# Another order of the value and gate units, a ring that opens place by place, and a refitted side sequence, in an 8-core hybrid encoder step

## The chip, the cores and the metric

The kernel runs on the 8 NeuronCores of one Trainium2 chip (two dies of four cores), one program on all of them, with no exchange between cores. The metric is device time in microseconds (us) of the slowest core; less is better.

## The reference

One layer of a streaming encoder. 512 prompt frames and 8 streams of 16 frames are normalised and projected by `w_in` (2048 x 4104); an mLSTM group (4 heads, keys of 128, values of 256) and an S5 state-space group read the same projection; both go through `w_out`, and a SwiGLU block of width 5632 follows. Everything is f32.

```
hm = rmsnorm(x, g_pre_mix);  proj = hm @ w_in          # q,k | v | og | gates | u
qk = silu(causal_conv(proj[:, :1024]))                 # 4 taps
num, den = mLSTM(q, k, v, li, lf)                      # scores * exp(decay) @ v, state c, n, m
out_a = rmsnorm_heads(num / den) * sigmoid(og)
y = S5(u): s_t = lam * s_{t-1} + B u_t;  y_t = C s_t + d * u_t
z = gelu(y);  out_b = z * sigmoid(z @ w_glu + b_glu)
x = x + rmsnorm(concat(out_a, out_b) @ w_out)
hf = rmsnorm(x, g_pre_ffn)
x = x + rmsnorm((silu(hf @ w_gate) * (hf @ w_up)) @ w_down)
```

## The kernel before

Each core has 64 prompt rows of its own and one stream of 16 rows, 80 rows in all, and for keys, values and `u` all 512 prompt rows up to its own. All weights go through every core as **units** of 1 MB: 128 partitions of 2048 f32. SyncE (the queue SP) loads unit n into a raw place. ScalarE rounds it to `hi` (L1164, two halves), VectorE writes the remainder `raw - hi` over the raw data (`lo`, L1569, two halves), and TensorE multiplies three pairs of parts (hi,hi), (hi,lo), (lo,hi). A semaphore `unit_done` counts TensorE's finished units.

Units by number: 0 to 3 keys, 4 to 11 the S5 input `u`, 12 to 31 values, queries and output gate (from `w_in`), 32 to 35 `w_glu`, 36 to 51 `w_out`, 52 to 183 the FFN. Up to unit 31 the loads go round three raw places and two `hi` places. From unit 32 on they go round a large ring (`RAW3` = 13 places, four of them joining late), which lies over the small ring and over `xt_hi`, the transposed input that units 0 to 31 read.

A value unit ("v") takes 48 matmuls for four row tiles (L691) and 8 for the stream (L701). A query ("q") or gate ("o") unit takes 12 (L672). Value half 0 is v0 to v3 (units 12 to 18), half 1 is v4 to v7. Gate half 0 is o0 to o3 and half 1 o4 to o7; unit o(j) of a half reads tiles 4j to 4j+3 of `xt_hi` alone. The order is the list `VO_ORDER`. In it before, units 20 to 31 are v4, o0, o1, v5, o2, o3, v6, o4, o5, v7, o6, o7.

Between the tiles TensorE does **side tasks**: small matmuls of S5 and mLSTM, strictly one after another by `SIDE_TURN`, each (but scores) followed by a copy on ScalarE or a product on VectorE. `SIDE[(n, t)]` places a task after tile t of unit n; t = 4 is the end of the unit. VectorE's and ScalarE's programs are written out by hand, so that `lo(n)`, the convolutions of two query heads (`convolve(H + 2)`, `convolve(H + 3)`) and `own_steps(a, b)` (steps a to b-1 of the S5 recurrence over half of the pairs, four chained products and sums each, wide to step 7 and narrow from step 8) run in exactly the order of the text. GpSimd does the other pairs.

Unit 31 and step 15 done, TensorE starts the S5 outputs (L978), here called **the y step**; behind it come the mLSTM numerators, `w_glu`, `w_out`, a norm, and the FFN.

```
                if RAW1 <= n < U_GLU:
                    sp.wait_ge(unit_done, n - RAW1 + 1)
                elif U_GLU <= n < U_GLU + len(RAW3_AFTER):
                    sp.wait_ge(unit_done, RAW3_AFTER[n - U_GLU])
```

Of the kernel before, what the change touches and what calls it, by code (L numbers as in the profile page):

```python
# [52 lines left out]
U_K, U_S5, U_V = 0, 4, 12  # L53
U_GLU, U_OUT, U_FFN = 32, 36, 52
# [19 lines left out]
RAW1, HI1, RAW3, HI3 = 3, 2, 13, 3  # L74


RAW3_PLACE = [2, 0, RAW1, 1] + list(range(RAW1 + 1, RAW3 - 4))
RAW3_AFTER = [U_GLU - 2, U_GLU - 1, U_GLU - 1] + [U_GLU] * (RAW3 - 6)


RAW3_JOIN = {U_GLU + 13: RAW3 - 3, U_FFN + 11: RAW3 - 2, U_FFN + 20: RAW3 - 1}
# [3 lines left out]


VO_ORDER = [("v", 0), ("q", 0), ("v", 1), ("q", 1), ("v", 2), ("q", 2), ("v", 3), ("q", 3),
            ("v", 4), ("o", 0), ("o", 1), ("v", 5), ("o", 2), ("o", 3), ("v", 6), ("o", 4), ("o", 5),
            ("v", 7), ("o", 6), ("o", 7)]

OUT_TILES = list(range(8, KT)) + list(range(8))
OUT_BANK = [0, 1, 6, 7]
# [21 lines left out]
    (16, 1): [("matrices", 0)], (16, 3): [("inputs", 0)], (16, 4): [("inputs", 1)], (17, 4): [("inputs", 2)],  # L114
    (18, 0): [("inputs", 3)], (18, 1): [("matrices", 1)], (18, 3): [("inputs", 4)], (18, 4): [("inputs", 5)],
    (19, 4): [("inputs", 6)], (20, 0): [("inputs", 7)], (20, 1): [("queries", 0)],
    (23, 3): [("tail", 0)], (23, 4): [("tail", 1)], (24, 4): [("keys", 0)], (26, 1): [("exps", 0)],
    (26, 3): [("scores", 0)], (29, 0): [("scores", 1)], (29, 1): [("stream", 0)]}
SIDE_TURN = {task: i + 1 for i, task in enumerate(task for slot in sorted(SIDE) for task in SIDE[slot])}
TURN_K = {(4, 2): 0, (4, 4): 1, (5, 1): 2, (5, 3): 3}  # L120
RQ = T - TQ
# [52 lines left out]
def build(nc, a, o):  # L174
# [8 lines left out]
    def at(name, shape, offset, dtype=F32):  # L183
        offset = int(offset)
        assert offset + int(np.prod(shape[1:])) * 4 <= M + 92 * KB, name
        return nc.alloc_sbuf_tensor_at(name, shape, dtype, offset=base + offset)
# [41 lines left out]

    raw3_at = [RING + 8 * KB * place for place in RAW3_PLACE] + [M + (9.5 + 8 * HI3) * KB, XT + 48 * KB, M + 53 * KB, M + 61 * KB]
    raw3 = [at(f"raw3_{s}", [P, UNIT], place) for s, place in enumerate(raw3_at)]  # L230
# [124 lines left out]
    with ExitStack() as ctx:  # L355
# [187 lines left out]
        def _(sp):  # L543
            def load(n):

                src, k = unit_source(n)
# [5 lines that stand above are left out]
                    if n == U_GLU + len(RAW3_AFTER) - 1:  # L552

                        sp.wait_ge(y_done, BLOCKS)
                        sp.wait_ge(c0_turned, 1)
                elif n in RAW3_JOIN and n < U_FFN:

                    sp.wait_ge(ob_ready, 2)
                    sp.wait_ge(unit_done, U_OUT)
                elif n in RAW3_JOIN:  # L560

                    sp.wait_ge(cp_done, 2)
                    sp.wait_ge(cs_done, 1)
                    if n == U_FFN + 20:
                        sp.wait_ge(rows_stored, 32)
                        sp.wait_ge(out_stored, 16 * OUT_SMALL)
                elif n >= U_GLU:
                    sp.wait_ge(unit_done, RAW3_BEFORE[n] + 1)
                sp.dma_start(as_unit(raw_of(n)[:, 0:512 * banks_of(n)], k), src).then_inc(raw_loaded(n), 16)
# [37 lines left out]
            for g in range(2):  # L607
                sp.dma_start((r_li, r_lf)[g][:], gate_dram[g]).then_inc(gates_loaded, 16)
            sp.dma_start(r_pad[:], a["pad_rows"]).then_inc(gates_loaded, 16)
            for n in range(U_S5 + 6, U_FFN + 12):  # L610
                load(n)
            sp.wait_ge(mix_normed, 4)
            sp.dma_start(g_post[:], a["g_post_ffn"].broadcast_to((TO, D))).then_inc(g_last_loaded, 16)
# [530 lines left out]
        def _(act):  # L1144
# [27 lines left out]
            for stage, t in PIPE:  # L1172
                n = ROWS[t]
# [181 lines left out]
            def side_copies(n, t):  # L1355
                for task in SIDE.get((n, t), ()):
                    kind, i = task
                    if kind == "scores":
                        continue
                    act.wait_ge(side_done, SIDE_TURN[task])  # L1360
                    m = SIDE_COPY[kind](i)
                    if m is not None:
                        m.then_inc(side_evac, 1)
                    if task == ("tail", 1):
                        act.wait_ge(side_evac, SIDE_TURN[task])
                        for r, name in enumerate(("conv_p", "conv_s")):
                            act.dma_start(o[name], tail_out[32 + HIST * r:32 + HIST * (r + 1), :]
                                          ).then_inc(rows_stored, 16)
                if (n, t) in TURN_K:
                    conv_fill(TURN_K[n, t]).then_inc(conv_filled, 1)  # L1370
# [26 lines left out]
            for i, (kind, u) in enumerate(VO_ORDER):  # L1397
                n = U_V + i
                c, j = divmod(u, 4)

                def value_evac(t):

                    first = 0 if t < PT else 2 * DSEQ
                    place = (t + 1) % TT if c == 0 else t
                    act.activation(va[c][0:ROWS[t], place, :, 0:DV],
                                   psum[first:first + ROWS[t], V_BANK[t], :].rearrange("p (h v) -> p h v", h=2),
                                   ACT.Copy).then_inc(v_stored, 1)

                if (kind, j) == ("v", 3):
                    act.wait_ge(ones_ready, 1) if c else act.wait_ge(bdiag_ready, 4)  # L1410
                for t in range(PT):
                    if (kind, j) == ("v", 3):
                        act.wait_ge(v_tile, PT * c + t + 1)
                        value_evac(t)
                    side_copies(n, t)
                if (kind, j) == ("v", 3):
                    act.wait_ge(unit_done, n + 1)
                    value_evac(PT)
                if (kind, j) == ("q", 3):
                    act.wait_ge(unit_done, n + 1)  # L1420
                    act.activation(q_row[:], psum[0:RQ, 7, :], ACT.Copy).then_inc(q_evac, 1)
                side_copies(n, PT)
                if n + 2 < U_GLU:
                    hi(n + 2)
                if n == U_V + 10:
                    query_copies_again()

            act.wait_ge(unit_done, U_GLU)
# [128 lines left out]
        def _(dve):  # L1557
# [14 lines left out]
            def lo(n):  # L1572

                lo_half(n, 0)
                lo_half(n, 1)
# [4 lines left out]
            for stage, t in PIPE:  # L1580
                n = ROWS[t]
# [230 lines left out]
            for seg, start in ((slice(0, SEQ), 0.0), (slice(SEQ, T), m0s[:])):  # L1812
                n = seg.stop - seg.start
# [35 lines left out]
            for c in range(2):  # L1849
                m = dve.memset(va[c][:, :, :, DV:VA1].rearrange("p t h o -> p t (h o)"), 1.0)  # L1850
            m.then_inc(ones_ready, 1)
            for n in range(22, 25):
                lo(n)
            convolve(H + 2)
            convolve(H + 3)
            own_steps(2, 3)
            for n in range(25, 28):
                lo(n)
            own_steps(3, 5)
            after_side(dve, "exps")  # L1860
            after(dve.tensor_copy(r_bt[:], dt[:, :, :, OWN - 1]))
            weigh_scores(0)
            own_steps(5, 6)
            for n in range(28, 31):
                lo(n)
            weigh_scores(1)
            own_steps(6, 8)

# [8 lines left out]
            dve.wait_ge(qg_ready, 1)  # L1877
            dve.tensor_copy(r_bt[0:1, 0, 0:1], r_bt[0:1, 0, 0:1]).then_inc(side_evac, 1)
            own_steps(8, 14)
            lo(31)  # L1880
            own_steps(14, 2 * FR)
            for end, col in enumerate((OWN - 1, TO - 1)):
                dve.tensor_copy(fin[:, :, end, first_half], su_a[:, :, first_half, col])
# [406 lines left out]
```

## Time and profile before

| | us |
|---|---|
| median of 3 runs (963.54 to 967.12) | 964.53 |
| the profiled execution's own time | 961.75 |
| span of its slowest core (core 1) | 960.0 |
| spans of all cores | 944.0 to 960.0 |
| TensorE busy on core 1 | 867.6 (90%) |
| VectorE, ScalarE, GpSimd busy | 654.1, 506.2, 242.9 |

The span is from the first to the last instruction of a core; the own time has 1.75 us around it. The profiled execution lies 2.8 us below the median. "PEclk" is the granted TensorE clock, 1.00 being 2.4 GHz and 0.50 being 1.2 GHz. "DMA share" is the mean busy share of the core's 16 DMA engines.

### The profile page before, as it was taken

What the parts mean: (1) busy time and instruction counts of PE and PEld (TensorE: products, weight loads), DVE (VectorE), ACT (ScalarE), POOL (GpSimd) and SP (SyncE); (2) the same over time, 40 slices, a digit from 0 to 9 for tenths busy, and PEclk for the clock granted to TensorE, in tenths of its full rate; (3) what the DMA queues carried; (4) which work ended last, traced back from release to release, by engine and by line L of the source; (5) the groups of instructions that cost most, each with busy time, mean ns of one, the idle gap of its engine ahead of it and who ended that gap; (6) DMA issues with size and microseconds to landing.
All of it is one profiled execution on the core that took longest, in us unless ns stands there. A gap on an engine that the chain in (4) does not pass through costs nothing.

```text
span 960.0 us, 11633 instructions; the slowest of 8 cores (944.0 to 960.0 us)
## 1 busy us (share of the span) xinstructions
PE 867.6 (90%) x4512; PEld 621.8 (65%) x4512; DVE 654.1 (68%) x857; ACT 506.2 (53%) x666; POOL 242.9 (25%) x447
## 2 busy tenths in 40 slices
PE   1499999999989898888899999999999989999895
PEld 1377899889766675656556766566666656655463
DVE  1562577366326977548676698789888888878775
ACT  1542424243223352422775657876777766667663
POOL 0000494218974979881000100000000000000001
PEclk9899999999999998989999889999999999999988
DMA  9974227642152334875999989999999999999991
GB/s 142 180 83 135 45 44 69 65 59 75 44 88 89 88 118 124 133 113 150 329 344 305 341 272 338 342 345 331 339 343 344 322 346 344 328 335 340 335 363 44
DMA packets 56545, 205.80 MB, mean 214 GB/s; under 512 B 16041, under 2 KB 16245, under 8 KB 39642
## 3 DMA queue, kind: packets, MB, share of 16 engines
q1 hardware_dynamic: 55246, 199.84, 72.7%
q0 software_dynamic: 1056, 4.13, 1.6%
q10 hardware_dynamic: 188, 1.09, 0.3%
q8 instruction: 35, 0.57, 0.2%
q14 instruction: 20, 0.16, 0.1%
HBM read 203.23 MB, written 1.82 MB: 214 GB/s over the span
## 4 chain that ended last, share of the span: by engine, by line
PE 63%; DMA 12%; DVE 11%; SPq 7%; ACT 5%; issue 2%; POOL 0%; POOLq 0%; ACTq 0%; DVEq 0%
PE psum L658 36%; PE psum L691 16%; DMA raw<-in_w_in 7%; SPq L572 5%; PE psum L672 4%; DVE lo L1569 4%; DMA raw<-in_w_up 3%; DMA raw<-in_w_gate 2%; ACT hi L1164 2%; SPq L575 1%; PE psum L701 1%; DVE ud_lo L1706 1%; PE psum L746 1%; PE psum L737 1%; PE psum L755 1%
## 5 line engine op out<-in xcount | busy, mean ns | idle before, releaser
L1569 DVE TENSOR_TENSOR lo<-raw,hi 128x1024 fp32r<-128x1024 f32 (+1 forms) x384 | 443.1, 1197 | 209.5 <-ACT hi L1164 208.5
L1164 ACT ACTIVATE hi<-raw 128x1024 fp32r<-128x1024 f32 (+1 forms) x384 | 371.1, 1016 | 220.7 <-PE psum L658 93.7
L691 PE MATMUL psum<-hi,xt_hi 128*128 128x512 f32 x320 | 136.3, 426 | 23.2 <-DVE lo L1569 14.3
L658 PE MATMUL psum<-hi,ht_hi 128*80 128x512 f32 x352 | 139.8, 397 | 6.8 <-ACT hid L1539 3.5
L658 PE MATMUL psum<-lo,ht_hi 128*80 128x512 f32 x352 | 138.8, 394 | 0.0
L658 PE MATMUL psum<-hi,ht_lo 128*80 128x512 f32 x352 | 138.7, 394 | 0.0
L691 PE MATMUL psum<-hi,xt_lo 128*128 128x512 f32 x320 | 130.6, 408 | 0.0
L691 PE MATMUL psum<-lo,xt_hi 128*128 128x512 f32 x320 | 129.3, 404 | 0.0
L2241 POOL TENSOR_TENSOR xres<-xres,mix 80x512 f32<-80x512 f32 x3 | 4.2, 1403 | 393.6 <-DVE mix L2065 393.6
L691 PEld LDWEIGHTS psum<-hi,xt_hi 128*128 128x128 f32 x320 | 78.1, 244 | 36.9 <-DVE lo L1569 11.0
L691 PEld LDWEIGHTS psum<-lo,xt_hi 128*128 128x128 f32 x320 | 77.9, 243 | 9.0
L691 PEld LDWEIGHTS psum<-hi,xt_lo 128*128 128x128 f32 x320 | 78.3, 245 | 7.5
L658 PEld LDWEIGHTS psum<-hi,ht_hi 128*80 128x80 f32 x352 | 52.3, 149 | 41.1 <-DVE lo L1569 6.8
L658 PE MATMUL psum<-hi,h_hi 128*80 128x512 f32 x176 | 71.0, 403 | 3.1 <-DVE h_lo L2037 3.1
L658 PEld LDWEIGHTS psum<-lo,ht_hi 128*80 128x80 f32 x352 | 52.4, 149 | 29.4 <-issue 0.5
L658 PE MATMUL psum<-lo,h_hi 128*80 128x512 f32 x176 | 70.8, 402 | 0.0
L658 PE MATMUL psum<-hi,h_lo 128*80 128x512 f32 x176 | 70.8, 402 | 0.0
L658 PEld LDWEIGHTS psum<-hi,ht_lo 128*80 128x80 f32 x352 | 52.3, 149 | 27.9 <-issue 0.4
L658 PEld LDWEIGHTS psum<-hi,h_hi 128*80 128x80 f32 x176 | 26.8, 152 | 18.5 <-DVE h_lo L2037 3.6
L672 PE MATMUL psum<-hi,xt_hi 128*80 128x512 f32 (+1 forms) x80 | 33.3, 416 | 5.8 <-DVE lo L1569 5.8
L658 PEld LDWEIGHTS psum<-lo,h_hi 128*80 128x80 f32 x176 | 26.8, 152 | 15.2 <-issue 1.2
L658 PEld LDWEIGHTS psum<-hi,h_lo 128*80 128x80 f32 x176 | 26.7, 152 | 15.0 <-issue 1.2
(395 smaller groups left out, 1129.9 us busy)
## 6 DMA issues: line engine op xcount, KB each, us to landing
raw<-in_w_down SPq DMA_DIRECT2D x44, 1024.0 KB, 28.2
raw<-in_w_in SPq DMA_DIRECT2D x32, 1024.0 KB, 9.4
raw<-in_w_gate SPq DMA_DIRECT2D x32, 1024.0 KB, 20.3
raw<-in_w_up SPq DMA_DIRECT2D x32, 1024.0 KB, 19.6
raw<-in_w_out SPq DMA_DIRECT2D x16, 1024.0 KB, 16.4
raw<-in_w_gate SPq DMA_DIRECT2D x16, 768.0 KB, 26.0
raw<-in_w_up SPq DMA_DIRECT2D x16, 768.0 KB, 24.7
xrow<-in_x_rows SPq DMA_DIRECT2D x4, 1024.0 KB, 32.2
```

The source lines that it names most:

```text
L572: sp.dma_start(dst, src).then_inc(small_loaded, 16)
L575: sp.dma_start(xrow[t][0:ROWS[t], :], x_rows[P * t:P * t + ROWS[t], :]).then_inc(rows_loaded[t], 16)
L658: m = pe.matmul(psum[0:TO, banks[c], :], row_tiles[rp][:, tile, :], w[wp][:, 512 * c:512 * (c + 1)], start=(first and wp == 0 and rp == 0) ...
L672: m = pe.matmul(out, rows[rp][:, k0 + k, cols], w[wp][:, 512 * k:512 * (k + 1)], start=(first and k == 0 and wp == 0 and rp == 0), stop=(l ...
L691: m = pe.matmul(psum[:, V_BANK[t], :], rows(rp, 4 * j + k, t), w[wp][:, 512 * k:512 * (k + 1)], start=(j == 0 and k == 0 and wp == 0 and r ...
L701: m = pe.matmul(psum[0:3 * DSEQ, V_BANK[PT], :], xs[:, 2 * j + k // 2, first:first + 3 * DSEQ], w[wp][:, 512 * k:512 * (k + 1)], start=(j ...
L737: m = pe.matmul(psum[:, OWN_BANK[h], 0:HALF], gate_parts[:, GP * k:GP * k + P], xt[rp][:, k, HALF * h:HALF * (h + 1)], start=(k == 0 and r ...
L746: m = pe.transpose(psum[:, r, P * q:P * (q + 1)], bpw[k % 2][:, r, q, :], ident[:])
L755: m = pe.matmul(psum[64 * b:64 * b + 64, 1, STEPS * g:STEPS * (g + 1)], u_row[i // 4][:, first:first + GI, :].rearrange("p i q -> p (i q)" ...
L1164: act.activation(hi_of(n)[:, half], raw_of(n)[:, half], ACT.Copy).then_inc(hi_ready, 1)
L1569: dve.tensor_tensor(lo_of(n)[:, half], raw_of(n)[:, half], hi_of(n)[:, half].bitcast(F32), ALU.subtract).then_inc(lo_ready, 1)
L1706: m = dve.tensor_tensor(ud_lo[k % 2][rows, q, :], u_own[rows, k, :], ud_hi[k % 2][rows, q, :].bitcast(F32), ALU.subtract)
```

## The change

The order of units 20 to 31 becomes v4, o4, v5, o5, v6, o6, v7, o7, o0, o1, o2, o3. `RAW3_PLACE` and `RAW3_AFTER` give the large ring's first ten units other places and earlier counts: unit 32 may be loaded when 29 units are done (before: 30), 33 and 34 at 30 (31), 35 to 37 at 31 (32), 38 to 41 at 32 as before. `EARLY_LOADS` is empty, so the loads stay in order of number. Seven side tasks move up by one to three units, and VectorE's and ScalarE's sequences follow.

```diff
-RAW3_PLACE = [2, 0, RAW1, 1] + list(range(RAW1 + 1, RAW3 - 4))
-RAW3_AFTER = [U_GLU - 2, U_GLU - 1, U_GLU - 1] + [U_GLU] * (RAW3 - 6)
+RAW3_PLACE = [5, 6, 2, 0, 3, 7, 1, 4, 8]
+RAW3_AFTER = [U_GLU - 3, U_GLU - 2, U_GLU - 2, U_GLU - 1, U_GLU - 1, U_GLU - 1] + [U_GLU] * 4
+EARLY_LOADS = {}
...
-            ("v", 4), ("o", 0), ("o", 1), ("v", 5), ("o", 2), ("o", 3), ("v", 6), ("o", 4), ("o", 5),
-            ("v", 7), ("o", 6), ("o", 7)]
+            ("v", 4), ("o", 4), ("v", 5), ("o", 5), ("v", 6), ("o", 6), ("v", 7), ("o", 7),
+            ("o", 0), ("o", 1), ("o", 2), ("o", 3)]
...
-    (23, 3): [("tail", 0)], (23, 4): [("tail", 1)], (24, 4): [("keys", 0)], (26, 1): [("exps", 0)],
-    (26, 3): [("scores", 0)], (29, 0): [("scores", 1)], (29, 1): [("stream", 0)]}
+    (22, 3): [("tail", 0)], (22, 4): [("tail", 1)], (23, 4): [("keys", 0)], (24, 1): [("exps", 0)],
+    (24, 3): [("scores", 0)], (26, 0): [("scores", 1)], (26, 1): [("stream", 0)]}
...
-                if n == U_V + 10:
+                if n == U_V + 9:
                     query_copies_again()
...
-            for n in range(22, 25):
-                lo(n)
+            lo(22)
             convolve(H + 2)
             convolve(H + 3)
             own_steps(2, 3)
-            for n in range(25, 28):
-                lo(n)
+            lo(23)
+            lo(24)
             own_steps(3, 5)
...
             own_steps(5, 6)
-            for n in range(28, 31):
-                lo(n)
+            lo(25)
+            lo(26)
             weigh_scores(1)
...
             own_steps(8, 14)
-            lo(31)
+            for n in range(27, 32):
+                lo(n)
             own_steps(14, 2 * FR)
```

VectorE around the second pair of query convolutions, before (`lo_1`, `lo_2`, `lo_0` are the remainders of units 22, 23 and 24; the first COPY begins `convolve(H + 2)`):

```order
L1850 MEMSET va_127 128x10
L1850 MEMSET va_128 128x10
L1569 TENSOR_TENSOR lo_1_78<-raw_1_75,hi_0_80 128x1024 x2
L1569 TENSOR_TENSOR lo_2_79<-raw_2_76,hi_1_81 128x1024 x2
L1569 TENSOR_TENSOR lo_0_77<-raw_0_74,hi_0_80 128x1024 x2
L1724 COPY conv_tail<-q_in 128x3
L1725 COPY conv_tail<-q_in 128x3
```

And in the changed kernel:

```order
L1855 MEMSET va_127 128x10
L1855 MEMSET va_128 128x10
L1574 TENSOR_TENSOR lo_1_78<-raw_1_75,hi_0_80 128x1024 x2
L1729 COPY conv_tail<-q_in 128x3
L1730 COPY conv_tail<-q_in 128x3
L1731 COPY q_in<-chan 128x3
L1741 TENSOR_SCALAR qq<-q_in,chan 128x64
```

The remainders of units 23 and 24 now stand behind both convolutions and one wide recurrence step.

ScalarE at the same place, before (`hi_0`, `hi_1`, `hi_0`, `hi_1` are units 22 to 25, `q_in` the input copies of the convolutions, `tail_out` the copies of the two "tail" tasks):

```order
L1164 ACTIVATE hi_0_80<-raw_1_75 128x1024 x2
L1164 ACTIVATE hi_1_81<-raw_2_76 128x1024 x2
L1164 ACTIVATE hi_0_80<-raw_0_74 128x1024 x2
L1332 ACTIVATE q_in<-psum 128x68
L1333 ACTIVATE q_in<-psum 128x16
L1319 ACTIVATE qq<-qq 128x80
...
L1319 ACTIVATE qq<-qq 128x80
L1295 ACTIVATE tail_out<-psum 6x512 x2
L1367 DMA out_conv_p<-tail_out 3x1024
L1367 DMA out_conv_s<-tail_out 3x1024
L1164 ACTIVATE hi_1_81<-raw_1_75 128x1024 x2
```

And in the changed kernel:

```order
L1169 ACTIVATE hi_0_80<-raw_1_75 128x1024 x2
L1169 ACTIVATE hi_1_81<-raw_2_76 128x1024 x2
L1337 ACTIVATE q_in<-psum 128x68
L1338 ACTIVATE q_in<-psum 128x16
L1324 ACTIVATE qq<-qq 128x80
...
L1324 ACTIVATE qq<-qq 128x80
L1300 ACTIVATE tail_out<-psum 6x512 x2
L1372 DMA out_conv_p<-tail_out 3x1024
L1372 DMA out_conv_s<-tail_out 3x1024
L1169 ACTIVATE hi_0_80<-raw_0_74 128x1024 x2
```

The convolution copies move ahead of `hi` of unit 24, and that `hi` comes behind the tail copies and their two stores.

VectorE ahead of the y step, before (narrow recurrence steps around the remainder of unit 31, `lo_1`):

```order
L521 TENSOR_TENSOR own_tmp_v_172<-lam_68,su_a 128x32
L522 TENSOR_TENSOR su_a<-su_a,own_tmp_v_172 128x2x16
L1569 TENSOR_TENSOR lo_1_78<-raw_1_75,hi_1_81 128x1024 x2
L519 TENSOR_TENSOR own_tmp_v_172<-lam_68,su_a 128x32
L520 TENSOR_TENSOR su_a<-su_a,own_tmp_v_172 128x2x16
```

And in the changed kernel:

```order
L522 TENSOR_TENSOR own_tmp_v_172<-lam_68,su_a 128x32
L523 TENSOR_TENSOR su_a<-su_a,own_tmp_v_172 128x2x16
L1574 TENSOR_TENSOR lo_0_77<-raw_0_74,hi_1_81 128x1024 x2
L1574 TENSOR_TENSOR lo_1_78<-raw_1_75,hi_0_80 128x1024 x2
L1574 TENSOR_TENSOR lo_2_79<-raw_2_76,hi_1_81 128x1024 x2
L1574 TENSOR_TENSOR lo_0_77<-raw_0_74,hi_0_80 128x1024 x2
L1574 TENSOR_TENSOR lo_1_78<-raw_1_75,hi_1_81 128x1024 x2
L520 TENSOR_TENSOR own_tmp_v_172<-lam_68,su_a 128x32
L521 TENSOR_TENSOR su_a<-su_a,own_tmp_v_172 128x2x16
```

The remainders of all of units 27 to 31 now stand between the same two recurrence steps.

## Rows read from the trace of the kernel before

**Rows 1.** The page: DMA in 40 slices of 24 us.

```profile
DMA  9974227642152334875999989999999999999991
GB/s 142 180 83 135 45 44 69 65 59 75 44 88 89 88 118 124 133 113 150 329 344 305 341 272 338 342 345 331 339 343 344 322 346 344 328 335 340 335 363 44
```

**Rows 2.** Cores: span and mean granted clock.

```profile
core 1: 960.0 us, clock 0.967
...
core 3: 959.8 us, clock 0.961
```

**Rows 3.** The y step on core 1, then core 3: ns min/median/max, first and last start.

```profile
L978 PE MATMUL psum<-su_a,cdiag x104: 232/233/257, 451.3 to 453.2; 128*32 128x80 f32 x104
L978 PE MATMUL psum<-su_a,cdiag x104: 232/233/257, 453.8 to 455.7; 128*32 128x80 f32 x104
```

**Rows 4.** Stretches of core 1: length, engines' busy time, PEclk, DMA share, GB/s.

```profile
424.00:436.00 12.00, 11.12 (x70) 9.14 (x68) 5.28 (x7) 3.09 (x4) 8.82 (x28) 0.82 0.87 133
436.00:443.70 7.70, 7.70 (x35) 5.71 (x34) 7.05 (x23) 1.47 (x4) 0.00 (x0) 1.00 0.01 1
443.70:451.30 7.60, 5.80 (x28) 3.21 (x27) 6.91 (x26) 2.49 (x3) 0.00 (x0) 1.00 0.68 216
```

**Rows 5.** The chain of core 1 in order of time: start, length, what.

```profile
357.24 9.22 DMA raw<-in_w_in
...
368.86 13.12 PE psum L691 x48
...
384.30 8.03 DMA raw<-in_w_in
...
394.79 5.98 PE psum L691 x24
...
412.80 2.78 PE psum L672 x12
415.60 14.26 DMA raw<-in_w_in
...
446.59 2.36 DVE lo L1569 x2
```

**Rows 6.** Core 1 during unit o1: columns as in rows 4.

```profile
362.10:366.60 4.50, 4.44 (x12) 2.15 (x12) 1.55 (x1) 0.11 (x1) 4.03 (x7) 0.66 1.00 216
```

**Rows 7.** VectorE's instructions on core 1: start, length, what.

```profile
373.47 0.39 DVE L1724 COPY conv_tail<-q_in 128x3 f32<-128x3 f32 x1
...
378.79 1.61 DVE L1738 SCALAR_TENSOR_TENSOR qq<-q_in,chan,qq 128x64 f32<-128x64 f32 x6
...
440.43 0.20 DVE L519 TENSOR_TENSOR own_tmp_v<-lam,su_a 128x32 f32<-128x32 f32 x1
...
446.34 0.22 DVE L522 TENSOR_TENSOR su_a<-su_a,own_tmp_v 128x32 f32<-128x32 f32 x1
```

**Rows 8.** Groups by form, core 1, 342.8 to 451.3 us: busy, mean ns.

```profile
L1164 ACT ACTIVATE hi<-raw 128x1024 fp32r<-128x1024 f32 x22 | 22.0, 1050 | 38.5 <-DMA raw<-in_w_in 31.4 <-PE psum L701 5.8 <-issue 1.3
...
L520 DVE TENSOR_TENSOR su_a<-su_a,own_tmp_v 128x288 f32<-128x288 f32 x7 | 5.6, 801 | 0.2
```

**Rows 9.** Loads of core 1 issued at 360.0, 412.8, 419.1: KB, us to landing.

```profile
raw<-in_w_in SPq DMA_DIRECT2D x1, 1024.0 KB, 9.6
raw<-in_w_in SPq DMA_DIRECT2D x1, 1024.0 KB, 8.0
raw<-in_w_in SPq DMA_DIRECT2D x1, 1024.0 KB, 16.3
```

**Rows 10.** SyncE's queue on core 1: issues, merged.

```profile
412.83 6.62 SPq L569 DMA_DIRECT2D raw<-in_w_in  x3
...
562.72 8.61 SPq L569 DMA_DIRECT2D raw<-in_w_gate  x4
```

**Rows 11.** Core 3: the load of unit 31, issue to landing.

```profile
raw<-in_w_in SPq DMA_DIRECT2D x1, 1024.0 KB, 12.5
```

**Rows 12.** Core 1 in the norm ahead of the FFN: columns as in rows 4.

```profile
553.00:559.00 6.00, 3.99 (x25) 2.90 (x24) 6.00 (x16) 3.64 (x6) 1.64 (x2) 0.64 0.78 234
```

More of the change, by code:

```diff
@@ L609, in _ @@
             sp.dma_start(r_pad[:], a["pad_rows"]).then_inc(gates_loaded, 16)
-            for n in range(U_S5 + 6, U_FFN + 12):
+            for n in range(U_S5 + 6, U_GLU):
+                load(n)
+                if n in EARLY_LOADS:
+                    load(EARLY_LOADS[n])
+            for n in range(U_GLU + len(EARLY_LOADS), U_FFN + 12):
                 load(n)
```

## The prediction, made before the changed kernel ran

> **What bounds the kernel now.** I read the page first. In its slices [rows 1] the DMA engines are nearly full from 456 us to the end, at about 340 GB/s, and only partly used before; in the w_in stage they move about 110 to 150 GB/s. So there are two regimes, and the change lies at their border.
>
> Then the cores [rows 2] beside the y step on each [rows 3]. From the y step to the end of the span core 1 takes 960.0 - 451.3 = 508.7 us and core 3 takes 959.8 - 453.8 = 506.0. What comes after the y step is thus nearly a constant, and what the change does to the start of the y step should arrive at the end. One more view says why a lead of the loads alone is not kept: in the norm ahead of the FFN the queue issues no weights until 562.7 [rows 10], since the large ring is full and waits for finished units, and the DMA share falls to 0.78 [rows 12]. The loads wait for TensorE there.
>
> Third the chain of core 1 [rows 5]: in the w_in stage it goes through loads (357.2, 384.3, 415.6 us), because two short gate units in a row free their places late for the value unit that follows. At the end it goes through VectorE, whose remainder of unit 31 stands among recurrence steps (446.6 us). Last the stretches [rows 4]: while v7 runs, the loads finish and the DMA engines idle from 436 to 443.7 (share 0.01), then run at 0.68 until the y step.
>
> **The change, step by step,** in times of core 1, the slowest. Everything up to the end of o(0), now o(4), at 360.0 is the same work.
>
> *The value units.* v5 can start at 362.1, where o1 starts now [rows 6], instead of 368.9: a gain of 6.8 at this point, and the wait for its load is gone. It takes 384.3 - 368.9 = 15.4 [rows 5] and 0.4 for the tail task, to 377.9.
>
> *o5 waits for VectorE.* Its load is the one that lands at 357.2 + 9.2 = 366.5 [rows 5]. Then come `hi` 2 x 1.05 [rows 8], the two convolutions, 373.5 to 380.4 = 6.9 [rows 7], one wide recurrence step, 4 x 0.80 = 3.2 [rows 8] (about 4 beside busy GpSimd, which I take), and half a remainder, 2.36 / 2 = 1.2 [rows 5]. Sum 380.7: TensorE waits 2.8. After such a wait a gate unit takes 4.5 at a granted clock of 0.66 [rows 6], that is for two thirds of it at 1.2 GHz, against 2.8 [rows 5], so o5 ends at 385.2, and v6 starts at 385.6 after the keys task.
>
> *o6 waits for VectorE.* v6 takes 412.8 - 394.8 = 18.0 [rows 5] with the same two side tasks in it: to 403.6. The product of its scores ends about 1.2 before that, then stand a wide step (3.2) and half a remainder (1.2): 406.8, a wait of 3.2 that was covered by a unit whose remainder was already made. o6 ends near 410.4.
>
> *v7.* I take 17.4, v6's time with slightly shorter side work, to 427.8; before it ended at 443.7. VectorE meanwhile has the second product (about 415.8), two wide steps 6.4, 0.5 of small work, six narrow steps, 440.4 to 446.6 = 6.1 [rows 7], and half a remainder 1.2: 430.0. So o7 waits 2.2 and ends at 433.
>
> *The last four gate units are bound by their loads.* With three places, the loads of units 29, 30 and 31 are issued when v7, o7 and o0 end: 427.8, 433 and about 436. The nearest rows are the same three numbers now: issued within 6.3 us of 412.8 [rows 10], the first landed after 8.0, the second (415.6) after 14.3 [rows 5], the third (419.1) after 16.3 [rows 9], which is 22.6 after the first issue. On core 3 the third took 12.5 [rows 11], that is 6.3 + 12.5 = 18.8 after the first issue. In that time the engines were busy 0.87 at 133 GB/s [rows 4]: these loads do not run at 340 GB/s. Now v7 hides them; in the new order nothing long stands behind them. The cost lies between 18.8 and 22.6 after 427.8; I take the middle, 20.7, so unit 31 lands at 448.5. Below that, the bound is a load issued at 436 that takes 8.0 [rows 9]: 444.
>
> Here the Trainium skill (DMA: Bandwidth & Descriptors, How a descriptor splits into AXI transactions) has a rule: a piece that does not start on a 256-byte boundary needs one more transaction. The 2048-byte pieces of w_in lie in rows of 16,416 bytes, so most would need 9 instead of 8, an estimate of 3.1 x 9/8 = 3.5 us per load, and unit 31 would land at the lower bound of 444. The rows show 5.5 to 9 us between such landings.
>
> *To the y step.* After the landing: `hi` half 1.05, both halves of the remainder 2.4, two narrow steps and the small copies 2.3 (448.95 to 451.3) [rows 3, 5]: 5.8; or o3 at the low clock, 2.3 + 4.4 = 6.7. I take 6.3: the y step at 454.8, against 451.3. This is **3.5 us later** on core 1. Core 3 has its y step at 453.8 now and starts the stretch at the same time within 0.1, so it loses about 1; core 1 stays the slowest.
>
> *The ring.* Unit 32 may now load at about 436, with unit 31, not at 443.7. Its data come behind unit 31's, near 448.5, at the full rate. By 451.3 that is 2.8 us x 0.34 = 0.95 MB, against 7.6 x 0.216 = 1.6 MB now [rows 4]. So the early opening fills a hole that is filled by slow w_in loads anyway, and costs or brings at most 2 us, which the full ring before the FFN takes back.
>
> Steps costed at nothing: the other ten places (same bytes, same order of loads), and ScalarE's `hi` of unit 24 behind two stores (it ends near 382, as VectorE comes free). If that cover is gone, v6 starts later by what is missing.
>
> **Sum.** Own time 961.75 + 3.5 = 965.3. The median before is 964.53, 1.0029 times the own time, so the prediction is **968**.
>
> **Rivals.**
> 1. *The last loads land quickly.* Units 23 and 24 landed only 3.1 us apart (366.5, and 360.0 + 9.6) [rows 5, 9]. Then unit 31 lands at 444, the y step is at 450.3, 1 us earlier: 963.5. Against it: the spacings 9.1 and 5.5 at the same place now. The Trainium skill's rule above (DMA: Bandwidth & Descriptors) would make this the case.
> 2. *VectorE is in time.* Without the waits of 2.8, 3.2 and 2.2 v7 ends at about 421 and unit 31 lands about 7 earlier; the y step comes at 448, or 444 with quick loads: 961 to 957, so 958.5 with the steps near 3.2 and a high clock throughout. Against it: the sums above are one chain on one engine, with 1 to 2 us of freedom each.
> 3. *The crush of loads.* If each of the last two lands 9.1 after the one before (415.6 + 14.3 - 420.8), unit 31 comes at 427.8 + 8 + 18.2 = 454, and the y step at 460.3, 9 later: 973.5. It decides from about 7.5 us between landings on. For it: w_glu and w_out loads of the cores that are ahead then run beside the last w_in loads.
>
> **Numbers.** What a measurement here can tell from no change is about 0.5%, 4.8 us: 959.7 and 969.4. Forecast 0.38 (its own range 965 to 971.5, 0.08 of it above 969.4); rival 1 0.25 (0.06 of it below 959.7); rival 2 0.15 (0.13 below); rival 3 0.22 (0.17 above). Faster 0.19, slower 0.25, the same 0.56. The range leaves out a tenth at each side: 956.5 to 974.
>
> **What would show it.** Right: TensorE's chain in the w_in stage has no DMA wait at v5, v6 and v7, but VectorE waits before o5, o6 and o7; v7 ends 14 to 18 us earlier than 443.7; then DMA waits before o1, o2 and o3, and unit 31 lands 19 to 23 after v7's end; the y step is at 453 to 457 on core 1, and the rest of the span is 506 to 509. No idle DMA between v7's end and the FFN. Wrong: w_in loads that land under 5 us apart there, a y step before 450, or an end that does not follow the y step (a rest of the span under 504), which would mean that the earlier loads do count.

## The result and the profile after

The changed kernel is slower: runs of 974.16, 977.04 and 977.38 us against 963.51 to 967.12 (median 964.03), ratio 1.0134 (95% interval 1.0115 to 1.0153). The median on record, 977.21, is over these three and one disturbed run, which the ratio leaves out. The forecast was 968.0 with a range up to 974.0, so the time lies outside the range.

The profiled execution took 974.16 us. Its cores, to be held against [rows 2]:

```profile
core 1: 956.1 us, clock 0.967
...
core 4: 951.9 us, clock 0.968
core 5: 972.4 us, clock 0.953
```

The y step (now L983), on core 1 and then on core 5, beside [rows 3]:

```profile
L983 PE MATMUL psum<-su_a,cdiag x104: 232/233/257, 452.4 to 454.3; 128*32 128x80 f32 x104
L983 PE MATMUL psum<-su_a,cdiag x104: 232/233/257, 465.3 to 467.2; 128*32 128x80 f32 x104
```

From the y step to the end core 5 takes 972.4 - 465.3 = 507.1 us, within the 506 to 509 of before. So the whole loss is made ahead of the y step. Cores 0, 3 and 7 look like core 5 (y step 465.2, 464.5, 466.0), cores 2, 4 and 6 like core 1 (452.4; theirs 447.8 to 450.6). The cores go in pairs (0 and 1, 2 and 3, ...), and in both kernels one core of each pair is behind; before by 9 to 12 us, now by 13 to 18. Which one it is changes from run to run.

The chain of waits of core 5 answers to [rows 5] (start, length, what):

```profile
379.89 1.25 DVE lo L1574
381.18 2.98 PE psum L677 x12
...
404.37 1.24 DVE lo L1574
405.65 4.57 PE psum L677 x12
...
429.55 1.33 DVE lo L1574
430.92 8.40 PE psum L677 x24
439.34 19.34 DMA raw<-in_w_in
458.70 1.07 ACT hi L1169
459.79 1.23 DVE lo L1574
461.07 4.35 PE psum L677 x12
465.42 2.35 PE psum L983 x128
```

VectorE stands ahead of o5, o6 and o7 as forecast, and then one load takes 19.3 us: unit 31. The loads of units 29, 30 and 31 of that core, issued in the us from 427, 436 and 439, are to be read beside [rows 9] (us to landing last):

```profile
raw<-in_w_in SPq DMA_DIRECT2D x1, 1024.0 KB, 5.9
...
raw<-in_w_in SPq DMA_DIRECT2D x1, 1024.0 KB, 11.7
...
raw<-in_w_in SPq DMA_DIRECT2D x1, 1024.0 KB, 19.3
raw<-in_w_glu SPq DMA_DIRECT2D x1, 1024.0 KB, 21.5
```

SyncE's queue on core 5 shows what is issued right behind unit 31: `w_glu` loads, unit 32 at 439.8, units 33 and 34 at 442.1 and 444.0, when o1 has ended (the fourth, when o2 ends at 455, counts for little).

```profile
402.35 37.36 SPq L570 DMA_DIRECT2D raw<-in_w_in  x5
439.75 17.73 SPq L570 DMA_DIRECT2D raw<-in_w_glu  x4
```

The stretches of core 5, columns as in [rows 4] (the last three are clock, DMA share and GB/s):

```profile
436.00:440.00 4.00, 4.00 (x17) 2.55 (x16) 2.36 (x2) 2.01 (x2) 0.00 (x0) 0.91 0.54 77
440.00:444.00 4.00, 2.07 (x10) 1.04 (x8) 0.00 (x0) 0.00 (x0) 0.00 (x0) 1.00 0.95 135
444.00:448.00 4.00, 0.00 (x0) 0.00 (x0) 0.00 (x0) 0.00 (x0) 0.00 (x0) 0.87 1.00 148
448.00:452.00 4.00, 1.55 (x4) 1.02 (x5) 2.36 (x2) 2.00 (x2) 0.00 (x0) 0.50 1.00 218
452.00:456.00 4.00, 2.96 (x10) 1.51 (x8) 0.00 (x0) 0.00 (x0) 0.00 (x0) 0.78 0.95 264
```

From 432 to 436 the engines of this core were busy 0.07, since unit 29 had landed at 433.0 and unit 30 waited for o7: three `w_in` loads never stood beside each other here. Two things more are to be seen. The DMA engines are busy all the time and move little: 135 GB/s at a share of 0.95. And from 440 to 456 they moved 4 x (135 + 148 + 218 + 264) KB = 3.06 MB, while units 30 and 31 together are 2.1 MB and unit 31 landed only at 458.7. At least 0.96 MB of `w_glu` thus went ahead of the end of unit 31: the loads of one queue don't wait for each other.

### The profile page after: what moved, and what is told of

Read it like the earlier page. It is cut to its first block, busy times and chain, and to the rows that moved or that the text cites. A ratio compares the mean times of both kernels' runs of the same rounds, so it can differ in the third digit from the quotient of the medians.

```text
span 972.4 us, 11633 instructions; the slowest of 8 cores (951.9 to 972.4 us)
## 1 busy us (share of the span) xinstructions
PE 870.7 (90%) x4512; PEld 625.8 (64%) x4512; DVE 657.8 (68%) x857; ACT 506.5 (52%) x666; POOL 241.0 (25%) x447
## 4 chain that ended last, share of the span: by engine, by line
PE 70%; DMA 12%; DVE 10%; ACT 5%; issue 1%; SPq 0%; POOL 0%; POOLq 0%; ACTq 0%; DVEq 0%
PE psum L663 39%; PE psum L696 18%; DMA raw<-in_w_in 6%; PE psum L677 6%; DMA xrow<-in_x_rows 4%; DVE lo L1574 3%; DMA raw<-in_w_up 2%; ACT hi L1169 2%; PE psum L706 2%; DVE ud_lo L1711 1%; PE psum L751 1%; PE psum L742 1%; PE psum L760 1%; DVE ud_hi L1707 1%; DVE hid L2037 1%
## 5 line engine op out<-in xcount | busy, mean ns | idle before, releaser
L677 PE MATMUL psum<-hi,xt_hi 128*80 128x512 f32 (+1 forms) x80 | 35.3, 441 | 23.1 <-DVE lo L1574 23.1
## 6 DMA issues: line engine op xcount, KB each, us to landing
raw<-in_w_out SPq DMA_DIRECT2D x16, 1024.0 KB, 10.8
```

Source lines behind the costliest of these rows:

```text
L677: m = pe.matmul(out, rows[rp][:, k0 + k, cols], w[wp][:, 512 * k:512 * (k + 1)], start=(first and k == 0 and wp == 0 and rp == 0), stop=(l ...
```

## The experiments

Theory 1: the last `w_in` loads of the core that is behind are slowed by w_glu loads, those of the other core of its pair (1a) or its own (1b). Theory 2: VectorE's remainders delay o7 and so the issue of units 30 and 31. Theory 3: the early opening of the ring makes 1 worse. Theory 4: the layout of `w_in`'s rows makes the loads slow. Theory 5: it is only the number of gate units behind v7.

The loads of one core are called its own, those of the other core of its pair the other's. The table holds all runs: the ratio to the kernel before on the same chip, the time of unit 31 from issue to landing and the y step on one core that is behind, and the granted clock of the profiled run. The clock differs by chip (0.90 to 0.91, or 0.96), so us after the y step are compared only at like clocks.

| kernel | ratio (95%) | unit 31 | y step | clock |
|---|---|---|---|---|
| changed kernel (core 0) | 1.0134 (1.0115 to 1.0153) | 20.9 | 465.2 | 0.96 |
| the same again (core 0) | 1.0114 (1.0094 to 1.0135) | 20.3 | 465.1 | 0.91 |
| ring opened as before (core 2) | 1.0069 (1.0046 to 1.0091) | 12.4 | 458.1 | 0.90 |
| four remainders moved ahead (core 1) | 1.0123 (1.0069 to 1.0178) | 23.8 | 474.8 | 0.90 |
| units 28 to 31 out of w_gate (core 3) | 1.0010 (0.9988 to 1.0033) | 7.3 | 452.7 | 0.90 |
| ring closed to unit 31's end (core 1) | 1.0011 (0.9989 to 1.0032) | 7.8 | 455.0 | 0.90 |
| ring opened when 31 has landed (core 0) | 1.0033 (1.0012 to 1.0055) | 10.8 | 455.8 | 0.91 |
| the same again (core 0) | 1.0042 (1.0024 to 1.0060) | 11.2 | 456.9 | 0.96 |
| one w_glu load let ahead (core 3) | one run, 969.07 to 961.42 | 10.9 | 457.6 | 0.96 |
| before, ring closed (core 2) | 0.9990 (0.9972 to 1.0007) | | 452.4 | 0.91 |
| three remainders ahead, ring as changed (core 0) | 1.0023 (1.0002 to 1.0045) | 12.8 | 455.2 | 0.97 |
| three ahead, ring as before (core 2) | 1.0013 (0.9996 to 1.0031) | 12.8 | 460.4 | 0.96 |
| three ahead, ring closed (core 3) | 0.9959 (0.9944 to 0.9974) | 6.2 | 446.9 | 0.91 |
| the same again (core 2) | 1.0038 (1.0023 to 1.0053) | 6.3 | 446.2 | 0.96 |
| three ahead, opened when landed (core 0) | 0.9996 (0.9960 to 1.0032) | 7.4 | 449.5 | 0.96 |
| the same again (core 3) | 0.9958 (0.9939 to 0.9977) | 7.2 | 449.1 | 0.97 |

**The ring opened as before.**

```diff
-RAW3_PLACE = [5, 6, 2, 0, 3, 7, 1, 4, 8]
-RAW3_AFTER = [U_GLU - 3, U_GLU - 2, U_GLU - 2, U_GLU - 1, U_GLU - 1, U_GLU - 1] + [U_GLU] * 4
+RAW3_PLACE = [2, 0, RAW1, 1] + list(range(RAW1 + 1, RAW3 - 4))
+RAW3_AFTER = [U_GLU - 2, U_GLU - 1, U_GLU - 1] + [U_GLU] * (RAW3 - 6)
```

> The changed kernel with the large ring's places and opening counts of before (unit 32 at 30 finished units, 33 and 34 at 31, 35 and on at 32). Theory 1 (the last w_in loads of the core that is behind are slowed by the w_glu loads of the other core of its pair, whoever opens them): both cores of a pair open later by one gate unit, about 3 us, so on the late cores unit 31 lands 2 to 4 us sooner, the y step comes at 461 to 463 instead of 465, the time is 974 to 976. Theory 2 (VectorE's remainders delay o7 and so the issue of units 30 and 31): nothing changes, 977 within 1. Theory 3 (the early opening is the whole cost): unit 31 lands 9 us after its issue as on core 1 before, the y step comes at 455, the time is 966 to 968. Theory 4 (the layout of w_in's rows alone): nothing changes.

One gate unit later in the opening took 7 to 8 us off the load of unit 31 and off the y step, more than theory 1 with its 2 to 4 us and less than theory 3's 10. Units 33 and 34 now came only when unit 31 had landed (at 453.9 and 454.3, after 452.3), so one own `w_glu` load stood beside it and not three. The early opening is about half of the loss.

**Four remainders moved ahead.**

```diff
             lo(22)
+            lo(23)
             convolve(H + 2)
...
-            lo(23)
             lo(24)
             own_steps(3, 5)
+            lo(25)
...
+            lo(26)
             own_steps(5, 6)
-            lo(25)
-            lo(26)
+            lo(27)
             weigh_scores(1)
```

> The changed kernel, with VectorE's remainders of units 23, 25, 26 and 27 each moved ahead of the convolutions or recurrence steps that stand before them, so that TensorE's gate units o5, o6 and o7 need not wait for them (1.4 + 3.3 + 3.8 us of waits on core 5 now). Theory 2 (these waits delay the issue of the last loads, which is what was mis-sized): v7 ends 3 to 4 us sooner, o7 another 3, units 30 and 31 are issued 5 to 7 us sooner, and the y step comes as much sooner: 459 to 461, time 971 to 973. Theories 1 and 4 (the loads flow at a rate that the other core's stream or the row layout sets): the issue comes sooner, but unit 31 lands only 2 to 4 us sooner, since the first ones then queue behind each other; time 973 to 976.

Missed by both. `lo(27)` now stood ahead of `weigh_scores(1)`, and TensorE waited 4.0 us inside v7 for VectorE before it went on with the rest of the unit. The cores ahead gained (y step 438.7 to 442.9 on three of them), those behind did not: unit 31 took 23 to 24 us, and the y step of the other three came at 465.1 to 465.5 (core 1 of the table is the latest). On core 5 unit 31 was issued 3.4 us sooner than in the repeat of the changed kernel and landed at the same time, 458.7 and 459.0. Only one own `w_glu` load was issued beside it in its first 13 us, but units 29 and 30 were still under way, so the number of own `w_glu` loads does not by itself give the time.

**Aligned rows.**

```diff
                 c, j = divmod(i, 4)
+                if n >= U_GLU - 4:
+                    return rows_of(w_gate, 4 * P * j, 512 * c), 4
```

> The changed kernel, but the last four gate units (28 to 31) load pieces of the same number and size out of w_gate, whose rows are 22,528 bytes apart, and not out of w_in, whose rows are 16,416 bytes apart; gate half 0 is computed with these wrong weights. Theory 4 (w_in's row layout makes these loads slow): units 29, 30 and 31 land 3 to 4 us after their issue or after each other, the last at about 444, the y step comes at 447 to 451, time 960 to 964. Theory 1 (the other core's stream takes the bandwidth, whatever is read): units 30 and 31 still take over 10 us on the late cores, the y step stays at 461 to 466, time 973 to 977.

Core 3, behind its pair: unit 29, alone on its core, then unit 31 with unit 32 behind it (issued at 426.6, 438.5 and 438.9), and its DMA engines in the stretch after:

```profile
raw<-in_w_gate SPq DMA_DIRECT2D x1, 1024.0 KB, 5.2
...
raw<-in_w_gate SPq DMA_DIRECT2D x1, 1024.0 KB, 7.3
raw<-in_w_glu SPq DMA_DIRECT2D x1, 1024.0 KB, 10.6
```

```profile
440.00:444.00 4.00, 1.24 (x6) 0.52 (x4) 0.00 (x0) 0.92 (x1) 0.00 (x0) 1.00 0.98 297
```

The ring is as open as in the change, and the other core of the pair ran at 382 GB/s; still unit 31 took 7.3 us, at 297 GB/s where the changed kernel's cores behind moved 131 to 178. Theory 4 holds for the loads, near enough (y step 452.7, expected by 451); but it is not alone, as the next kernel shows. The distance of the rows and their alignment to 256 bytes were changed together, so which of the two it is stays open.

**The ring closed.**

```diff
-RAW3_AFTER = [U_GLU - 3, U_GLU - 2, U_GLU - 2, U_GLU - 1, U_GLU - 1, U_GLU - 1] + [U_GLU] * 4
+RAW3_AFTER = [U_GLU] * 10
```

> The changed kernel with all ten first units of the large ring opened only when unit 31 is finished, so that no w_glu load runs on any core before its own unit 31 is through. Theory 1 (the stream of the other core of the pair slows the last w_in loads): the late core's units 30 and 31 are issued at 436 and 439 while the early core of its pair is still at its own o2 and o3 (until about 447 to 452), so they land within 11 us of their issue, at 447 to 450, and the y step of the late cores comes at 454 to 457; the first w_glu load comes about 17 us later, which the full ring ahead of the FFN takes back: time 966 to 970. Theories 2, 4 and 5 (VectorE, row layout, five gate units in a row as such): the y step stays at 463 to 466 on the late cores and the time is 976 or above.

Core 1, behind: unit 31, and the stretch in which it and unit 30 run.

```profile
raw<-in_w_in SPq DMA_DIRECT2D x1, 1024.0 KB, 7.8
```

```profile
440.00:444.00 4.00, 3.48 (x16) 1.92 (x14) 1.47 (x2) 0.03 (x1) 0.00 (x0) 1.00 0.99 220
444.00:448.00 4.00, 0.23 (x1) 0.22 (x2) 1.50 (x2) 2.00 (x2) 0.00 (x0) 1.00 0.88 288
```

The same `w_in` loads, with no `w_glu` load beside them on either core, take 7.8 us. So it needs both: `w_in`'s rows, and `w_glu` loads beside them. Theory 5 falls, and VectorE's waits (theory 2) do not make the loss by themselves: five gate units in a row and the waits are still there, and the y step is back at 455.

**Whose w_glu loads? The ring opened when unit 31 has landed.**

```diff
+                    if n == U_GLU:
+                        sp.wait_ge(raw_loaded(U_GLU - 1), 16 * raw_use(U_GLU - 1))
```

(Unit 32 also waits for 30 finished units, not 29.)

> The changed kernel itself once more, beside the kernels of this group on one chip, since the granted clock was 0.90 on the chip of the first group and 0.96 where the change was measured. Every theory expects a ratio of 1.012 to 1.015 to the kernel before, late cores with their y step near 465 and unit 31 landing over 15 us after its issue. A ratio under 1.009 would mean that the 1.0069 of the ring opened as before is not a gain.

> The changed kernel, with unit 32 issued only when the core's own unit 31 has landed (and 30 units are done), so that a core's own w_glu loads never stand beside its own last w_in loads. The early core of a pair then opens its ring at about 442 to 446, while the late core's units 30 and 31 (issued at 436 and 439) are still under way. Theory 1a (the other core's stream is what slows them): unit 30 is quick, unit 31 still lands 9 to 14 us after its issue, the y step of the late cores is at 456 to 460, ratio 1.004 to 1.009. Theory 1b (the core's own w_glu loads, which share its 16 DMA engines, slow its unit 31): unit 31 lands within 8 us as with the closed ring, the y step is at 453 to 456, ratio 1.000 to 1.003.

> Once more the changed kernel with only this altered: unit 32 is issued when the core's own unit 31 has landed. Beside a kernel before at a granted clock of 0.96 it should show the y step of the late cores at 455 to 458, 504 to 508 us from there to the end, ratio 1.002 to 1.006, if opening the ring at 447 to 449 on the late cores is early enough for the FFN. If it is too late, the end comes 511 to 516 after the y step and the ratio is 1.008 to 1.013.

Here the core's own `w_glu` loads never run beside its `w_in` loads, while the other core's do. Core 0 is behind and core 1 ahead, in the changed kernel as in this one. The two cores in the changed kernel, first core 0, then core 1:

```profile
440.00:444.00 4.00, 0.32 (x2) 0.00 (x0) 0.00 (x0) 0.00 (x0) 0.00 (x0) 0.94 0.99 173
444.00:448.00 4.00, 0.00 (x0) 0.00 (x0) 0.59 (x1) 1.68 (x2) 0.00 (x0) 0.50 0.95 163
440.00:444.00 4.00, 2.83 (x12) 1.53 (x11) 0.91 (x1) 0.00 (x0) 0.00 (x0) 1.00 1.00 238
444.00:448.00 4.00, 0.55 (x2) 0.38 (x3) 1.83 (x2) 2.00 (x2) 0.00 (x0) 0.63 0.98 312
```

And in the kernel that opens when unit 31 has landed:

```profile
440.00:444.00 4.00, 1.15 (x6) 0.45 (x4) 0.36 (x1) 1.45 (x2) 0.00 (x0) 1.00 1.02 188
444.00:448.00 4.00, 3.09 (x10) 1.92 (x11) 2.00 (x2) 0.55 (x1) 0.00 (x0) 0.76 0.80 148
440.00:444.00 4.00, 4.00 (x11) 2.31 (x10) 3.73 (x11) 0.51 (x1) 0.00 (x0) 0.50 0.94 260
444.00:448.00 4.00, 4.00 (x103) 2.92 (x105) 0.78 (x4) 0.00 (x0) 0.00 (x0) 1.00 0.99 308
```

The other core streams as fast (260 and 308 GB/s against 238 and 312), and core 0 moves about as much. But all of it is now units 30 and 31, and unit 31 lands after 10.8 us, not 20.9. While the other core streams, the own loads thus cost some 10 us; the other's stream alone is the step from 7.8 (nothing beside) to 10.8, some 3 us. By the expectation's own ranges that is 1a for unit 31 (9 to 14, where 1b had at most 8) and between the two for the y step and the ratio. The repeat at a clock of 0.96 shows the same (11.2), and was as expected in y step and ratio. The changed kernel repeated on the second chip gave 1.0114, so the chip is not the reason.

But the own loads alone do not cost 10 us either. Core 4 of the changed kernel is ahead of core 5. Its unit 31, issued at 432.7, has the same three own `w_glu` loads beside it (433.1, 435.5, 435.9), while core 5 issues its first only at 439.8:

```profile
raw<-in_w_in SPq DMA_DIRECT2D x1, 1024.0 KB, 9.3
```

```profile
434.00:438.00 4.00, 1.44 (x7) 0.65 (x5) 0.34 (x1) 1.43 (x2) 0.00 (x0) 1.00 1.04 280
438.00:442.00 4.00, 3.06 (x10) 1.94 (x11) 2.02 (x2) 0.58 (x1) 0.00 (x0) 0.77 1.03 314
```

That is 280 and 314 GB/s where core 5 had 135 and 148 from 440 to 448, and unit 31 took 9.3 us on core 4 and 9.3 to 11.9 on the four cores ahead (12.0 to 16.4 in the repeat, where the other's `w_glu` loads ran beside its last 3 to 8 us), against 7.4 to 10.2 with the own loads held back. So the costs are not a sum of two parts: own loads alone cost core 4 at most some 2 us, the other's alone cost 3, both together 12 to 13. The lines fit this account: the other's stream takes the core down to 148 to 188 GB/s, and own loads then take a share of what is left. That much is argued; no run here has own `w_glu` loads on a core behind while the other stands still.

**One w_glu load let ahead.** `RAW3_AFTER = [U_GLU - 3] + [U_GLU] * 9`.

> The changed kernel with only the first load of the large ring let ahead (unit 32 at 29 finished units, as in the change), all others when unit 31 is finished. Beside unit 31 then stands one w_glu load of the core's own instead of four. Theory 1b with a cost per load: unit 31 lands 10 to 12 us after its issue (7.8 with none, 19 to 20 with four), the y step of the late cores at 457 to 459. If the first w_glu load alone is enough to break the order of the w_in loads: 15 us or more, the y step at 461 or later.

It landed after 10.9, as theory 1b with a cost per load expected: with one `w_glu` load let ahead unit 31 takes some 3 us more than with none, with three 12 to 13. But the edit holds back the other core's loads as well, so this is no price of an own load; and with the ring opened as before, where one own load stood beside it too, it was 12.4. (The expectation counts four; the fourth is issued only some 4 us before the landing.)

**The kernel before with its ring closed.** `RAW3_AFTER = [U_GLU] * (RAW3 - 3)`.

> The kernel before with its large ring closed until unit 31 is finished (before: unit 32 at 30 finished units, 33 and 34 at 31). There the late core's last w_in loads have landed at 436, when the early core of its pair issues its first w_glu load at 435.7. Theory 1: nothing is left to protect, so only the later opening is seen, which the full ring ahead of the FFN takes back: ratio 0.998 to 1.003. If instead closing the ring is a gain of its own, whatever the order of the units: 0.988 to 0.996, as large as in the changed kernel.

Nothing is gained where nothing ran beside.

**Three remainders ahead.** Now `lo(23)` and `lo(25)` as above, `lo(26)` where it was after `own_steps(5, 6)`, and `lo(27)` behind `own_steps(6, 8)`, with the ring as changed, as before, closed, or opened when unit 31 has landed.

> The changed kernel with VectorE's remainders of units 23, 25 and 27 moved ahead as in the kernel that also closed the ring, but with the ring opening as in the change. It splits that kernel's gain in two. Theory 1b (a core's own w_glu loads slow its last w_in loads while they stand beside them): the last loads are issued 6 us sooner, but unit 31 still takes 17 to 20 us from its issue, so the y step of the late cores comes at 459 to 461, not at 446, ratio 1.005 to 1.010. Theory 2 (VectorE's waits are the main cost): most of the gain comes without the closed ring, the y step at 450 to 454, ratio 0.998 to 1.002.

> The changed kernel with the remainders of units 23, 25 and 27 moved ahead and the ring's places and counts of before (unit 32 at 30 finished units instead of 29). Own loads beside unit 31 as the cause: two w_glu loads stand beside it instead of three or more, and it lands 10 to 12 us after its issue; the y step of the late cores at 451 to 454, ratio 0.998 to 1.002. If only the very first w_glu load matters: as with the early opening, unit 31 12 to 13 us, y step 454 to 455, ratio 1.002.

> The changed kernel with the ring closed until unit 31 is finished, and VectorE's remainders of units 23, 25 and 27 moved ahead (23 ahead of the convolutions, 25 ahead of the first scores, 27 right behind own_steps(6, 8)). Theory 1 with 2 as its second part (once no stream disturbs the last loads, what delays their issue counts fully): o5, o6 and o7 no longer wait (1.4 + 3.3 + 3.8 us), the last loads are issued 6 to 8 us sooner, the y step of the late cores comes at 447 to 450, ratio 0.990 to 0.996. If the loads themselves are the bound (they are taken at a fixed rate whenever they are issued): the y step at 453 to 456, ratio 1.000 as with the ring closed alone.

> Once more the kernel with the ring closed until unit 31 is finished and the remainders of units 23, 25 and 27 moved ahead, in more rounds and possibly on another chip, since it came out at 0.9959 of the kernel before on one chip and its neighbour, which opens the ring when unit 31 has landed, at 0.9996 on another. If the y step decides (late cores at 446 instead of 452), it is 0.993 to 0.997 on any chip. If the two cores of a pair, now only 2 to 5 us apart, are granted a lower clock together, as in several runs of the neighbour (0.93 to 0.94 on both cores of a pair, where the kernel before has 0.96 to 0.97), it is 0.998 to 1.002 on a chip that grants 0.96 to the kernel before.

> The remainders of units 23, 25 and 27 moved ahead, and unit 32 issued when the core's own unit 31 has landed. Theory 1b: as quick as with the ring closed in the last w_in loads but for the other core's stream, 3 us on the late cores: the y step at 447 to 451, ratio 0.994 to 0.999, the same as or a little behind the kernel with the ring closed (0.996). If the w_glu loads that come about 8 us earlier count at the end: ratio 0.990 to 0.993.

> Once more the kernel with the remainders of units 23, 25 and 27 moved ahead and the ring opened when the core's own unit 31 has landed. If the y step and the opening decide (late cores 447 to 449, ring opened at 442): the end 504 to 506 after the y step, ratio 0.992 to 0.996 on any chip. If it is the clock of the pairs, granted 0.93 to 0.94 in 7 of its 10 runs before: 0.998 to 1.002, with such pairs in most runs again.

With the ring as changed, the y step fell from 465 to 455, between both theories. The waits of o6 and o7 were worth more than their 7 us: unit 30 is now issued at 427.6 and lands at 437.5, 1.9 us after the first `w_glu` load is issued, and not at 448 beside three of them. So unit 31 has the three `w_glu` loads to itself and takes 12.8 us, not 20. Either remedy alone, this or the closed ring, takes the y step from 465 to 455, and both together to 446 to 447: in the y step the two about add up, and VectorE's waits are as much a part of the loss as the open ring. The ring as before on top changed nothing that can be told (1.0013; the 460.4 of core 2 comes from the slowest of ten runs, 970.79 for a median of 964.86, and why that core was so late is open).

The closed ring gave 0.9959 on one chip and 1.0038 on another, with the y step at 446 to 447 in both. The second has a clock of 0.96. There, core 2 of the closed ring's kernel, in the norm ahead of the FFN and inside the FFN:

```profile
540.00:570.00 30.00, 27.53 (x154) 20.28 (x154) 25.74 (x42) 16.01 (x28) 1.83 (x2) 0.89 1.00 304
700.00:800.00 100.00, 91.91 (x377) 56.22 (x376) 76.11 (x70) 65.51 (x70) 0.00 (x0) 0.94 0.99 336
```

and core 5 of the changed kernel:

```profile
540.00:570.00 30.00, 26.67 (x168) 20.74 (x167) 20.41 (x38) 18.03 (x36) 3.98 (x7) 0.94 0.88 293
700.00:800.00 100.00, 99.18 (x433) 63.36 (x431) 83.67 (x73) 72.64 (x76) 0.00 (x0) 1.00 0.99 338
```

In the changed kernel the loads have room ahead of the FFN (share 0.88, the ring is full) and TensorE is busy 99.2 of 100 us. With the ring closed there is no room (1.00), and TensorE lacks 7 us of work in that stretch: from the y step to the end it takes 965.9 - 446.2 = 519.7 us instead of 507. On the chip with 0.91 TensorE was busy for all of the 100 us from 700 to 800 (core 3, at a clock of 0.81), and the debt is smaller: on the four cores behind, the y step to the end took 529.6 to 535.6 us, against 527.0 to 531.1 in the changed kernel there.

The ring opened when unit 31 has landed pays it: the first `w_glu` load is issued at 443.3 on core 3, 5.8 us ahead of its y step, and the end comes 956.7 - 449.1 = 507.6 after that. Core 2 with the ring closed, then core 3 with this ring, around the opening:

```profile
445.00:460.00 15.00, 12.77 (x182) 8.72 (x180) 7.50 (x22) 9.75 (x12) 0.93 (x1) 1.00 0.76 221
```

```profile
445.00:460.00 15.00, 14.37 (x186) 9.53 (x185) 7.36 (x25) 7.61 (x11) 0.93 (x1) 1.00 0.99 300
```

The two ran on different chips, both with a clock of 0.96 to 0.97. The opening at 446.3 is 3.0 us later, the end 9.2; the DMA engines were used 0.76 and not 0.99 there, but where all of the other 6 us go was not taken apart. The cores of the last run:

```profile
core 3: 956.7 us, clock 0.970
...
core 7: 960.4 us, clock 0.962
```

On this chip it beats the kernel before: 0.9958 (0.9939 to 0.9977). On another chip it did not: 0.9996 (0.9960 to 1.0032). There, 7 of its 10 runs had a pair of cores with a clock of 0.93 to 0.94 on both, which none of the 18 runs of the kernel before in that ratio had. It did not come again in the 12 runs on the second chip; why is open.

## Why the prediction was wrong

- **v5, o5, v6, o6, v7.** Right in the times: forecast for o5 380.7, o6 406.8, end of v7 427.8; measured on core 5 381.2, 405.7 and 427.1. In part that is luck, as the sizes inside were off both ways: the wait before o5 was 1.4 us for 2.8, and o5 took 3.0 for 4.5.
- **o7.** VectorE's six narrow steps, forecast at 6.1, took 7.6 (421.9 to 429.5), and o7 ran at the low clock, 5.4 us; it ended at 436.3, not 433. The loads of units 30 and 31 were issued about 3.3 later for it (439.3, not 436).
- **The failed step: the ring.** "Its data come behind unit 31's", at a cost of at most 2 us. They did not come behind but beside. Unit 31 was to take 448.5 - 436 = 12.5 us and took 19.3, 6.8 more; with the ring closed it took 7.8. The nearest rows [rows 5, 9] had three `w_in` loads beside each other and no `w_glu` load on either core of the pair; the term taken from them, 20.7 after v7, had no room for the loads that the change itself puts there. The crush of three `w_in` loads did not come at all: unit 29 landed after 5.9 us, before unit 30 was issued. The Trainium skill (DMA: Bandwidth & Descriptors, Why a DMA increments its semaphore by 16 and not by 1) says that a load's engines finish independently of each other and that the semaphore waits for the last. The 3.06 MB above agree: at least 0.96 MB of the loads behind moved ahead of unit 31's landing. Which engines were late no row here shows.
- **The sum.** 3.3 (issue) + 6.8 (load) + 0.3 (landing to y step, 6.6 for 6.3) = 10.4; the y step came at 465.3, 10.5 after the 454.8. The rest of the span was 507.1 for the 508.7 of core 1: 10.5 - 1.6 = 8.9, own time 974.16 for 965.3.
- **Rival 3** (973.5) came closest in time, with half of its reason: it put the crush down to the cores ahead. Measured, their stream alone costs some 3 us, and 12 to 13 only with the core's own loads beside it.
- **Rival 1** and its rule: by the Trainium skill (DMA: Bandwidth & Descriptors, How a descriptor splits into AXI transactions) a piece off a 256-byte boundary costs one transaction more, an estimate of 0.4 us per load. For a load by itself the traces are near it: unit 29, alone on its core, landed after 5.1 to 5.3 us from aligned rows (6.1 on one core) and after 5.7 to 6.4 in the changed kernel (up to 8.8 in its repeat). With `w_glu` loads beside, aligned pieces saved over 12 us on unit 31 (7.3 for 20.3); there the measurement decides.
- **The full ring takes it back.** This held for the kernel before with its ring closed, at a clock of 0.91 (0.9990). It did not for the ring closed with the three remainders ahead at 0.96: there the way from y step to end grew by 10 to 13 us.
- **The rest of the span** follows the y step: right for the changed kernel.

## What to carry to other kernels

A load that is let out early is not free because it stands behind the urgent one in the queue: count what else is under way when the last urgent load is issued, your own loads and those of the core beside. Try opening the buffer for the next stage when the last urgent load has landed, not when its place comes free and not when its consumer is done; here it gained 0.4% on one chip and nothing on another. And before leaving a queue closed, look whether the next stage still has DMA share to spare.

## What was not expected of the hardware

- Loads of `w_in` (2048-byte pieces, rows 16,416 bytes apart) moved 220 and 288 GB/s with no `w_glu` load on either core of the pair. With three own `w_glu` loads and the other core quiet it was 280 and 314 in all; with the other core streaming too the core moved 131 to 178, at a DMA share of 0.95 to 1.03; pieces of the same size from rows 22,528 bytes apart 297 in the same company. The cause inside the memory or the DMA engines is open.
- The order of two kernels changed with the chip: at a granted clock of 0.91 the closed ring with the remainders ahead won (0.9959), at 0.96 it lost (1.0038). From 700 to 800 TensorE was busy 100.0 us on the first and 91.9 on the second, so the likely reason is that the bound of the FFN goes over from TensorE to the loads.
- The time that one core of a pair is behind the other (y step 9 to 18 us later) is there in both kernels, and either core can be the one; with the ring closed and the remainders ahead it is 2 to 5 us in most pairs.
